# A planned kernel of eight cores: attention in two halves per block, SP's transfers sorted by time, other durations in the plan

### What does this kernel compute?

```python
x += concat(A(h), B(h)) @ w_out_ab        # layer 0; h = rmsnorm(x), [qA|kA|vA|uB|vB] = h @ w_in_ab
    # A: 8 query heads on 2 key heads, window 128: softmax(q k^T / 8 + bias, sink) v
    # B: gelu(u) * (W_s layernorm(gelu(v)) + b), chunks of 128
x += (rmsnorm_head(hgrn2(q, f, i)) * sigmoid(g)) @ w_out_c      # layer 1; [q|f|i|g] = rmsnorm(x) @ w_in_c
    # S_t = diag(f_t) S_(t-1) + (1 - f_t) i_t^T ; o_t = S_t^T q_t, 8 heads of 128 x 128
x += (silu(h @ w_gate) * (h @ w_up)) @ w_down                   # after each; h = rmsnorm(x), 2816 columns
```

### What does the change do?

An attention block's units AT1 (scores, exponential, product with the bias table) and AT2 (product with the values, division) become two units each, one for each key head `q`: AT1 takes two banks where it took four, and AT2 one where it took two. The arithmetic is the same. Planned durations are changed in many units. Some waits for transfers enter the plan as a lag in us after a unit (`lags`). SP's transfers become a list of errands, each with an expected time, sorted by it; the wait ahead of each transfer stays, and the sample states are fetched when a ring of four slots permits. The tanh of HF waits for the bank of HQ two heads before.

```diff
--- before
+++ after
-        three = (Unit("N1", st, [("act", 1.15), ("pool", 1.2)], blk=blk, gain=gain), Unit("NH", st, [("act", 1.05)], blk=blk, gain=gain),
+        three = (Unit("N1", st, [("act", 1.3), ("pool", 1.0)], blk=blk, gain=gain), Unit("NH", st, [("act", 1.2)], blk=blk, gain=gain),
...
-        seq.append(Unit("QK", st, [("pe", MM(8, 768 if f else 256)), ("act", 1.35 if f else 0.6), ("dve", 0.85 if f else 0.3), ("pool", 2.3 if f else 0.9)], 2 if f else 1, [kv, q0, q1] if f else [kv], blk=b, norms=[n2[b]], mixer=m))
+        seq.append(Unit("QK", st, [("pe", MM(8, 768 if f else 256)), ("act", 1.2 if f else 0.6), ("dve", 0.85 if f else 0.3), ("pool", 2.45 if f else 1.1)], 2 if f else 1, [kv, q0, q1] if f else [kv], blk=b, norms=[n2[b]], mixer=m))
         if ga:
             seq.append(ga.pop(0))
         seq.append(Unit("QN", st, [("dve", 1.4 if f else 0.7)], blk=b, mixer=m))
         if b - 1 in full:
-            seq.append(Unit("AT2", st, [("pe", 0.6), ("dve", 2.2)], 2, blk=b - 1, mixer=m))
+            seq += [Unit("AT2", st, [("pe", 0.28), ("dve", 1.0)], 1, blk=b - 1, q=g, mixer=m) for g in range(2)]
...
         if f:
-            seq.append(Unit("AT1", st, [("pe", 0.9), ("act", 2.4), ("dve", 0.7)], 4, blk=b, mixer=m))
+            seq += [Unit("AT1", st, [("pe", 0.44), ("act", 1.25), ("dve", 1.0)], 2, blk=b, q=g, mixer=m) for g in range(2)]
...
-    seq.append(Unit("AT2", st, [("pe", 0.6), ("dve", 2.2)], 2, blk=full[-1], mixer=m))
+    seq += [Unit("AT2", st, [("pe", 0.28), ("dve", 1.0)], 1, blk=full[-1], q=g, mixer=m) for g in range(2)]
...
-    gw = [Unit("GWS", st, [("pe", 0.3), ("dve", 0.3)], 1, blk=b, mixer=m) if b == SB else Unit("GV2", st, [("pe", 0.47), ("dve", 1.2), ("pool", 1.3)], 1, blk=b, mixer=m) for b in st.body]
+    gw = [Unit("GWS", st, [("pe", 0.3), ("dve", 0.3)], 1, blk=b, mixer=m) if b == SB else Unit("GV2", st, [("pe", 0.47), ("dve", 1.4), ("pool", 1.25)], 1, blk=b, mixer=m) for b in st.body]
...
-        hf = [Unit("HF", st, [("pe", MM(8 * nt, width / nt)), ("act", ex + 0.2), ("dve", 0.4)], nt, [wf], h=2 * p + hh, p=p, norms=[n2[b] for b in st.body] if p == 0 else [], mixer=m) for hh in range(2)]
+        hf = [Unit("HF", st, [("pe", MM(8 * nt, width / nt)), ("act", ex + 0.1 * nt), ("dve", 2.1 if st.samples else 0.6)], nt, [wf], h=2 * p + hh, p=p, norms=[n2[b] for b in st.body] if p == 0 else [], mixer=m) for hh in range(2)]
...
-        hl = [Unit("HL", st, [("act", ex), ("dve", 0.6 + nf * 0.3)], h=2 * p + hh, p=p, mixer=m) for hh in range(2)]
-        he = [Unit("HE", st, [("act", 2 * ex + 0.2), ("dve", 0.75)], h=2 * p + hh, p=p, mixer=m) for hh in range(2)]
+        hl = [Unit("HL", st, [("act", ex + 0.25), ("dve", 1.1 + nf * 0.36)], h=2 * p + hh, p=p, mixer=m) for hh in range(2)]
+        he = [Unit("HE", st, [("act", 2 * ex + 0.35), ("dve", 1.1 if st.samples else 0.15 + 0.14 * nf)], h=2 * p + hh, p=p, mixer=m) for hh in range(2)]
...
-        h1 = [Unit("HS1", st, [("pe", 0.07 * nf), ("dve", 0.2 + 0.14 * nf + 0.35 * nf), ("act", 0.4 * nf)], len(groups(fb, 4)), h=2 * p + hh, p=p, mixer=m) for hh in range(2)]
+        h1 = [Unit("HS1", st, [("pe", 0.07 * nf), ("dve", 0.2 + 0.14 * nf + 0.5 * nf), ("act", 0.4 * nf)], len(groups(fb, 4)), h=2 * p + hh, p=p, mixer=m) for hh in range(2)]
...
-        h2 = [Unit("HS2", st, [("pe", 0.13 * nf), ("act", ex), ("dve", 0.2 + 0.28 * nf), ("pool", 1.6)], len(groups(qb, 4)), h=2 * p + hh, p=p, mixer=m) for hh in range(2)]
-        hy = [Unit("HY", st, [("dve", 0.2 + 0.14 * nf)], h=2 * p + hh, p=p, mixer=m) for hh in range(2)]
+        h2 = [Unit("HS2", st, [("pe", 0.13 * nf), ("act", ex), ("dve", 0.25 + 0.28 * nf), ("pool", 0.8 + 0.14 * nf)], len(groups(qb, 4)), h=2 * p + hh, p=p, mixer=m) for hh in range(2)]
+        hy = [Unit("HY", st, [("dve", 0.25 + 0.14 * nf)], h=2 * p + hh, p=p, mixer=m) for hh in range(2)]
...
-                       Unit("SSQ", st, [("pe", 2.0), ("pool", 2.6), ("dve", 1.4)], 2, h=h, p=p, q=0, mixer=m), Unit("SSQ", st, [("pe", 2.0), ("pool", 2.6), ("dve", 1.4)], 2, h=h, p=p, q=1, mixer=m),
-                       Unit("SSY", st, [("dve", 0.5), ("act", 0.3), ("pool", 0.9)], h=h, p=p, mixer=m), Unit("SSZ", st, [("dve", 0.5)], h=h, p=p, mixer=m), Unit("SSE", st, [("pe", 0.1), ("act", 0.25)], 1, h=h, p=p, mixer=m)])
+                       Unit("SSQ", st, [("pe", 2.0), ("pool", 2.2), ("dve", 1.5)], 2, h=h, p=p, q=0, mixer=m), Unit("SSQ", st, [("pe", 2.0), ("pool", 2.2), ("dve", 1.5)], 2, h=h, p=p, q=1, mixer=m),
+                       Unit("SSY", st, [("dve", 0.65), ("act", 0.5), ("pool", 1.0)], h=h, p=p, mixer=m), Unit("SSZ", st, [("dve", 1.05)], h=h, p=p, mixer=m), Unit("SSE", st, [("pe", 0.1), ("act", 0.25)], 1, h=h, p=p, mixer=m)])
...
@@ -430,10 +430,14 @@
             n += [x.three[2] for x in back(u, u.k, NHB if u.k == "N1" else 1)]
             if u.src is None and st is STAGES[1]:
                 n += kinds["O"][0:1]
+                u.lags[kinds["O"][0]] = 6.0 + 2.0 * (u.blk - 5)
             if u.src is None and st is STAGES[2]:
                 n += get("GU", layer=1, j=0)[0:1] + [x for x in kinds["NH"] if (x.blk, x.gain) in ((0, 0), (1, 2))]
             if u.src is None and st is STAGES[3]:
-                n += kinds["GXS"]
+                n += kinds["GXS"] if u.blk == 15 else []
+                x = next(x for x in kinds["D"] if x.layer == 1 and x.ends and x.blk == min(u.blk - 12, 4))
+                n.append(x)
+                u.lags[x] = 22.0
         elif u.k in ("NH", "N2", "SNH", "SN2"):
             n.append(u.three["1H2".index(u.k[-1]) - 1])
...
+            n += kinds["TB"] + get("QK2", blk=u.blk - 1) + get("QK2", blk=u.blk) + back(u, "AT2", 2)
         elif u.k == "AT2":
-            n += [kinds["AT1"][u.no]] + kinds["PP2"] + back(u, "AT3", 2) + (kinds["QKT"] if st.samples else [])
+            n += [kinds["AT1"][u.no]] + kinds["PP2"] + kinds["AT3"][u.no // 2 - 2:u.no // 2 - 1] * (u.no > 3) + (kinds["QKT"] if st.samples else [])
         elif u.k == "AT3":
-            n += [kinds["AT2"][u.no]]
+            n += kinds["AT2"][2 * u.no:2 * u.no + 2]
         elif u.k == "GV":
             n += back(u, "GX", 2)
...
-            n += kinds["GVS"] + get("GX", st=st) + [x for x in kinds["D"] if x.layer == 1 and x.ends and x.blk in (3, 4)]
+            x = next(x for x in kinds["D"] if x.layer == 1 and x.ends and x.blk == 4)
+            n += kinds["GVS"] + get("GX", st=st) + [x]
+            u.lags[x] = 22.0
         elif u.k == "GWS":
             n += kinds["GXS"] + [x for x in get("GA", st=st, c=3) if SB in inside(st, x.lo, x.n, [SB])]
...
+            n += (back(u, "HS1", 2) + back(u, "HQ", 2) + (get("SSA", h=u.h - 2) if st.samples else [])) if u.p else []
         elif u.k == "HL":
             n += [kinds["HF"][u.no]]
...
-            n += get("SSA", h=u.h) + get("HK", st=st, h=u.h)
+            n += get("SSA", h=u.h) + get("HK", st=st, h=u.h) + back(u, "SSQ", 4)
+            for x in back(u, "SSQ", 4):
+                u.lags[x] = 20.0
         elif u.k == "SSY":
             n += get("SSQ", h=u.h) + back(u, "SSE", 1)
...
-                x.ready = max(x.ready, end + LAT[n])
+                x.ready = max(x.ready, end + LAT[n] + x.lags.get(u, 0.0))
             if x.left == 0:
                 ready[n].append(x)
-    turns["sp"] = sorted(units + [t for t in dict.fromkeys(t for u in units for t in u.w) if t.keeper], key=lambda x: x.landing if x.k == "TILE" else x.end)
     return turns
+
+
+class Errand:
+
+
+    def __init__(self, k, t, u=None, no=0):
+        self.k, self.t, self.u, self.no = k, t, u, no
+
+
+def errands(kinds):
+
+    out, one = [], lambda k, **kw: next(u for u in kinds[k] if all({"blk": u.blk, "gain": u.gain, "layer": u.layer, "ends": u.ends, "h": u.h}[x] == y for x, y in kw.items()))
+    for t in dict.fromkeys(t for k in kinds for u in kinds[k] for t in u.w):
+        if t.keeper:
+            out.append(Errand("KEEP", t.landing, t))
+    first = [u for u in kinds["GU"] if u.j == 0 and u.lo == u.st.sl((u.st.body if u.layer == 0 else u.st.out)[0]).start]
+    c0 = first[2].starts[0]
+    o0 = kinds["O"][0]
+    out.append(Errand("ROW", o0.w[1].landing, o0, 5))
+    out.append(Errand("ROW", o0.w[1].landing, o0, 6))
+    for blk in (7, 8, 9):
+        out.append(Errand("ROW", max(o0.w[1].landing, kinds["WS"][0].end, kinds["TB"][1].end) + 0.01, o0, blk))
+    out.append(Errand("ROWS", c0))
+    for blk in (10, 11):
+        out.append(Errand("ROW", c0 + 0.1, None, blk))
+    for blk, u in ((12, one("NH", blk=0, gain=0)), (13, one("NH", blk=1, gain=2))):
+        out.append(Errand("ROW", max(c0 + 0.2, u.end), u, blk))
+    for i, u in enumerate(first[6:8]):
+        out.append(Errand("CACHE", u.end + 3.0, u, i))
+    q = kinds["QNS"][0]
+    out.append(Errand("NEW", q.end, q))
+    out.append(Errand("VROW", max(q.end, kinds["QKT"][0].w[1].landing), kinds["QKT"][0]))
+    g = kinds["GXS"][0]
+    out.append(Errand("GVS", g.end))
+    for u in kinds["D"] + kinds["DS"]:
```

(205 more changed lines are left out.)

15 lines of the change are left out of this document (removed).

### What did one profiled run look like?

The page is one execution under the profiler, slowest core; times in us unless marked ns, Lnnn a source line. Parts: engine busy times, 40 slices in busy tenths (PEclk is TensorE's granted clock), DMA queues, the critical chain, the costliest instruction groups (busy, mean ns, idle before and its releaser), DMA issues.

```text
span 1758.8 us, 35802 instructions; the slowest of 8 cores (1747.2 to 1758.8 us)
## 1 busy us (share of the span) xinstructions
PE 1613.2 (92%) x11831; PEld 988.1 (56%) x11831; DVE 955.6 (54%) x1939; ACT 709.5 (40%) x1335; POOL 445.1 (25%) x760
## 2 busy tenths in 40 slices
PE   4689999989998999997999999988788899999998
PEld 2345445656656666564465757554455367676443
DVE  3654544655545775653444555465655547655333
ACT  4755233543345673742034513353333256443100
POOL 3432232112221222420422232222322321212110
PEclk9899999999999999998999999997999899999999
DMA  9848899968979779688596989975567355463742
GB/s 201 167 59 124 138 175 184 163 99 135 209 146 178 133 139 196 111 223 180 167 223 162 172 206 174 225 136 139 142 162 161 127 156 146 110 171 101 250 153 81
DMA packets 77999, 278.17 MB, mean 158 GB/s; under 512 B 8848, under 2 KB 10544, under 8 KB 77792
## 3 DMA queue, kind: packets, MB, share of 16 engines
q0 software_dynamic: 56544, 204.50, 61.7%
q1 hardware_dynamic: 21280, 71.39, 11.7%
HBM read 368.60 MB, written 50.36 MB: 238 GB/s over the span
## 4 chain that ended last, share of the span: by engine, by line
PE 75%; DVE 9%; issue 6%; ACT 3%; POOL 3%; DMA 3%; DVEq 0%; SPq 0%; ACTq 0%; POOLq 0%
PE bank L834 63%; PE bank L1042 5%; DVE tf L1519 2%; PE bank L868 1%; DMA wt<-wall 1%; DVE tf L1557 1%; POOL wt L1661 1%; PE bank L954 1%; DMA wsc<-wt 1%; ACT hb L1149 1%; POOL qst L1647 1%; DVE tf L1504 1%; DVE hT L1345 1%; PE bank L1049 1%; DVE sm L1511 1%
## 5 line engine op out<-in xcount | busy, mean ns | idle before, releaser
L834 PE MATMUL bank<-hT,wt 128*128 128x264 bf16 (+3 forms) x5184 | 843.3, 319 | 6.8 <-DVE ft L1350 4.3
L834 PEld LDWEIGHTS bank<-hT,wt 128*128 128x128 bf16 x5184 | 507.6, 99 | 290.3 <-issue 24.7
L834 PE MATMUL bank<-wt,af 128*128 128x512 bf16 x1452 | 331.2, 381 | 2.6 <-DVE af L1355 2.3
L1661 POOL DMA_DIRECT2D wt<-wall x272 | 150.7, 558 | 675.4 <-PE bank L834 519.2
L1154 ACT ACTIVATE ft<-bank 128x320 f32<-128x320 f32 (+3 forms) x264 | 122.6, 464 | 368.8 <-PE bank L834 367.9
L1350 DVE SCALAR_TENSOR_TENSOR ft<-ft,bank 128x320 f32<-128x320 f32 (+3 forms) x264 | 137.4, 520 | 180.1 <-ACT ft L1154 179.2
L834 PEld LDWEIGHTS bank<-wt,af 128*128 128x128 bf16 x1452 | 139.9, 98 | 162.2 <-issue 7.8
L1360 DVE SCALAR_TENSOR_TENSOR X<-bank,X 128x512 f32<-128x512 f32 x132 | 91.1, 690 | 162.7 <-PE bank L834 162.7
L1355 DVE TENSOR_TENSOR af<-ft,bank 128x320 bf16<-128x320 f32 (+3 forms) x264 | 138.4, 524 | 53.1 <-DVE ft L1350 37.0
L1661 POOL DMA_DIRECT2D wt<-wsc x124 | 68.5, 553 | 288.1 <-PE bank L834 206.8
L1042 PE MATMUL bank<-wt,hT 128*128 128x256 bf16 x1056 | 129.9, 277 | 1.8 <-DVE hT L1345 1.6
(11 more groups left out here) (223 smaller groups left out, 1531.6 us busy)
## 6 DMA issues: line engine op xcount, KB each, us to landing
wt<-wall POOLq DMA_DIRECT2D x252, 512.0 KB, 10.8
wt<-wsc POOLq DMA_DIRECT2D x112, 512.0 KB, 5.3
wsc<-wt SPq DMA_DIRECT2D x52, 512.0 KB, 9.6
X<-xin SPq DMA_DIRECT2D x18, 512.0 KB, 10.2
y<-X SPq DMA_DIRECT2D x16, 512.0 KB, 4.3
X<-sin SPq DMA_DIRECT2D x16, 512.0 KB, 7.3
sts<-X SPq DMA_DIRECT2D x16, 512.0 KB, 4.0
wt<-wall POOLq DMA_DIRECT2D x20, 384.0 KB, 10.9
```

Source lines behind the costliest of these rows:

```text
L834: i = e.matmul(out, lhsT=lhs(k), rhs=rhs(k), start=(k == 0), stop=(k == nk - 1))
L1661: e.dma_start(out=W[:, u.slot, 0:u.cols], in_=src).then_inc(w_in[u.slot], 16)
```

### How long did it take before?

| | |
|---|---|
| time, median of 3 runs | 1759.46 us (1758.93 to 1759.89) |
| the profiled execution's own time | 1760.67 us |
| its span (slowest core) | 1758.8 us; the cores 1747.2 to 1758.8 us |
| TensorE (PE) busy | 1613.2 us, 92% |
| VectorE (DVE) busy | 955.6 us, 54% |
| ScalarE (ACT) busy | 709.5 us, 40% |
| GpSimd (POOL) busy | 445.1 us, 25% |
| mean granted clock of TensorE, this core | 0.969 |
| chain that ended last | PE 75%, DVE 9%, issue 6%, ACT, POOL and DMA 3% each |

### What was expected?

The prediction took TensorE to bound the kernel, working 1613.2 of 1758.8 us. Gains of 4, 4 and 7 us, less 5 us for new waits, took 1759.5 to about 1749.5; it predicted 1750 us, 8 times in 10 between 1734 and 1765.

### Faster or slower?

The edit saved 1.8% of the run time.

The changed kernel takes 1727.53 us (median of four executions) where the kernel before takes 1759.46 us (median of three) on the same chip: a ratio of 0.9822 (95% interval 0.980 to 0.9843), 32 us less.

A forecast was written before the change was run, and what follows sets the result against it.

The forecast's parts named there:

- the third term: HGRN stage with samples, from 1232 us on: several VectorE steps were planned too short, 7 us expected back.
- the lower clock: Its cost counted as winnable beside TensorE's idle time; 0.76 quoted for the 44 us before 1232 us, no size given.
- The attention term: Attention: TensorE can go on after two probability tiles, cutting waits of 8.6 and 3.2 us; 4 us won.
- The late weight tile near 800 us: Between 790 and 836 us, durations nearer the trace should move GpSimd's weight issue ahead; TensorE lost 9.3 us, 4 us counted.
- New waits: After the first attention block every order shifts, and SP's transfers with it; 5 us set against the gains.

### Why was the prediction wrong?

The direction held, faster, and the place was named; the time, 1727.53 us, lies 22 us below the 1750 forecast and outside its range of 1734 to 1765 us.

The step that failed is the size of the third term. The prediction gave the HGRN stage with samples 7 us, because several VectorE steps were planned too short there. It measured 33.8 us (about 2.5 of them matmuls of the down projection that moved into the next stretch): between ScalarE's 177th and 199th gate activation (of 264 on a core), the stretch beside which this stage's HGRN runs, the median of the cores fell from 310.2 to 276.4 us. This is the main cause of the outcome, and it is shown: with the corrected HGRN durations alone in the old kernel that stretch took 271.7 us and the kernel 1730.3 us. The mechanism was the one argued, as far as the waits show it. TensorE takes its work in a fixed order; the plan placed HGRN matmuls where it believed their operands ready, VectorE delivered them later (HF, the first unit of a head, for example, took 2.04 us of VectorE where 0.4 was planned), and TensorE stood ahead of them with feed-forward work behind. Of its idle time in the stretch, 38.9 of 47.1 us were such waits, and 14.6 of 23.7 after the change.

That the durations came right is not what is shown, though. In the new order VectorE's part of HF took 1.39 us where the changed plan books 2.1, and SSZ, a step of the sample units, 0.59 where it books 1.05. The planner is plain Python in the kernel file, and run by itself it expects 295.7 us for this stretch in the kernel before, which took 310.2, and 299.6 us in the changed one, which took 276.4. The old plan was too hopeful and the new one is too careful, so long bookings that put each HGRN matmul behind its operand explain the gain as well as correct ones; no run tells the two apart.

The size went wrong in two ways. The prediction showed two windows of 44 us and one kind of wait, the gated output, and put the term at 7 us without working it out from them; over the whole stretch TensorE idled 47.1 us, 38.9 of them for five kinds of operand. And it left the lower clock out of the sum, though it had quoted it: the stretch ran at a mean granted clock of 0.91 (of 2.4 GHz, the other level being 1.2), and with half the idle time at 0.96, so nearly the same matmuls were busy 12.2 us less. The Trainium skill's page "TensorE: Matmul & The Clock Gate", section "What's actually happening", says that the slower state is the default and that activity releases it; the trace agrees, 0.91 with 47.1 us idle and 0.96 with 23.7. The sum of the idle time alone does not set it: with the HGRN durations alone in the old kernel this stretch ran at 0.97 with 25.5 us idle.

The attention term was 4 us. TensorE's waits for the scaled probabilities and the normalised output fell from 11.8 to 6.7 us, and the stretch up to the 89th gate by 4.0 us. The sum was right by luck: with the halves alone in the old kernel that stretch was 17.4 us shorter and the kernel at 0.9889 of its time, though these two waits fell by 2.1 us only, and the rest of the change gave most of it back. Which part did is open; the corrected HGRN durations are not the whole of it, since without them the changed kernel has 5.4 us there.

The late weight tile near 800 us was to give 4 us; TensorE's wait fell from 9.3 to 7.0 us. GpSimd no longer stands 17.6 us for the sums ahead of a weight issue there, so that wait was not all that made the tile late; its transfer is 17.15 us of the chain that ended last, 21.01 before. New waits were to cost 5 us: the HGRN stage without samples, the last one, went from 210.3 to 219.8 us, and to 222.7 with the HGRN durations alone. Of these 9.5 us about 2.5 are the moved matmuls, and TensorE's idle time on core 0 rose from 6.2 to 10.6 us, so the term was about right.

Undoing and isolating the other parts: SP's sorted transfers with their lags alone left the time (ratio 1.0025, 0.996 to 1.0089) and the stretch (310.1 us). The wrong correction, VectorE's old HGRN durations times 0.8, made the kernel slower, 1.0247. That any new order would do is thus not so, but one finding keeps it from being dismissed: all of the change except the HGRN durations also ran the stretch in 291.0 us, 19 less than before (5.1 of them moved matmuls), and the kernel in 1743.51 and 1745.58 us, though neither the transfers alone nor the halves alone moved the stretch. So the corrected durations are enough for the gain, but about half of it comes without them. What in the rest (the durations of the norms and the attention's units, or a combination) did this was not run. Nor is the gain that of one unit: HF's duration, furthest off, alone left the stretch at 310.1 us, all the prompt heads' gave 292.5, the sample units' 306.5, all together 271.7.

### What carries over to other kernels?

Where a plan fixes the order of every engine, compare the planned duration of each step with its rows in the trace, stage by stage; here three kinds of step, booked 21 us too short in one stage, belong to a group whose longer booking alone shortened that stage by 38 us; of the whole change's gain there, a third (12.2 of 35.5 us on core 0) came as less busy time of TensorE, at a granted clock of 0.96 instead of 0.91. Compare again in the new order: there a step can be shorter than booked (1.39 us of 2.1), and the comparison doesn't show whether exact bookings or careful ones are better. Measure the gain of each part by stretches cut at equal progress: by the sum of such stretches the HGRN durations alone gave 28 us, the halves alone 19, and the whole change 29, so gains of an order don't add up. Count too which matmuls fall into a stretch, as here up to 5.1 us of work moved over its ends. When sizing a wait, add up every operand that the engine waits for in the stage, and the clock, not the one largest row.

### What did the runs show of the hardware?

Some instructions of VectorE took much longer beside those of GpSimd: HF's scaling of 128 x 528 f32 2.79 us against 0.48, and its scaling of the 16 sample columns, 128 x 16 f32, 2.59 us against 0.29. The first of these in the kernel before, once beside GpSimd's issue of a weight tile and its product on the sample states and once nearly without them (start, length):

```profile
1200.49 0.53 POOL L1661 DMA_DIRECT2D wt<-wsc  x1 [3.32 <-PE bank L834]
1200.59 2.79 DVE L1504 TENSOR_SCALAR tf<-tf,pp 128x528 f32<-128x528 f32 x1 [3.78 <-PE bank L1109]
1201.04 2.04 POOL L1736 TENSOR_TENSOR X<-X,sm 128x512 f32<-128x512 f32 x2
```

```profile
1310.16 0.48 DVE L1504 TENSOR_SCALAR tf<-tf,pp 128x528 f32<-128x528 f32 x1
```

It ends 0.30 us after GpSimd's pair (1203.38 and 1203.08). In the stage with samples this scaling met GpSimd's products at five of eight heads before (mean 1384 ns) and at three of eight in the changed kernel (mean 1009 ns). The Trainium skill's page "SBUF — State Buffer", section "SBUF: two separate sides", says that the two engines share a pair of ports that one instruction holds to its end while the other is blocked; on VectorE's side it names some kinds of instruction only. The lengths agree, and so does the order here: GpSimd's issue began 0.10 us ahead of VectorE's instruction, its products followed at once, and VectorE's ended behind them. At 1267.95 us VectorE's record began 0.05 us ahead of GpSimd's products and the scaling still took 1.37 us, so the start of a record alone doesn't tell which came first.

So this part of HF has no one duration. It took 2.04 us a head before, 1.39 in the changed kernel and 1.08 with the HGRN durations alone; the planned 2.1 us is the mean of the old order, and the order itself decides how often the long case comes.
